# Gate projections moved into the latent attention: one PSUM bank for them, two instead of three for the q and k projections

## The chip, the cores and the metric

The kernel runs on one core of a Trainium2 chip. The metric is device time in microseconds (us) of one execution. Three executions of the kernel before took 2601.02, 2599.38 and 2598.16 us; the median is 2599.38 us.

## The reference, cut to what matters

One decoder layer over 16 meta tokens and 1024 real tokens of width 1024, in float32: a half feed-forward block, token mixing, another half feed-forward block. The change lies in token mixing:

```
fq, fk, fv, f_logit, c_q, c_kv, k_rope, gate_logit = split(u @ w_in)
o_fox = merge_heads(block_causal_attention(fq, fk, fv, log_f_cum)) @ w_branch_fox     # 8 heads of 64
q  = split_heads(rms_norm(c_q) @ mla_w_uq, 8)            # 8 heads of 96 (64 + 32 turned by rope)
kv = split_heads(rms_norm(c_kv) @ mla_w_ukv, 8)          # k_nope 64, v 64
q, k = rms_norm(q), rms_norm(concat(k_nope, k_rope))     # then rope on the last 32
o_mla = merge_heads(block_causal_attention(q, k, v)) @ w_branch_mla
g_fox, g_mla = split(sigmoid(gate_logit + b_gate))       # gate_logit: 1024 -> 2 x 1024
return (g_fox * o_fox + g_mla * o_mla) @ w_out
```

The gate logits need only `u`, which is there before either attention runs.

## The kernel before, in words

All tensors stand transposed: features on the 128 partitions, tokens along the free axis. A product that must be exact to float32 is made of three: each operand is split into a high part that TensorE takes at full rate (`F32R`) and the rest, and `mm3` (lines 71 to 75) issues high x high, low x high, high x low. ScalarE (ACT) makes the high parts, VectorE (DVE) or GpSimd (POOL) the rests.

The stages run one after the other: first feed-forward, forget gate, forgetting attention (`fox_attention_phase`), `latent_phase` (the compressed q and kv), `latent_attention_phase`, `gate_phase`, the output projection `wout` (`out_unit`), second feed-forward. Within a stage each engine has its own list of instructions, written out by hand and run in order; semaphores join them.

**Latent attention** (lines 2116 to 2619). Eight heads, two to a pair. While head h has its scores, exponentials and weighted sums made, head h+1 is prepared. A head has 14 steps (`NW`), one for each block of keys against up to 512 queries (`ST_UNITS`). The order on TensorE in step w is in `head` (lines 2476 to 2488): `products(w)` of the next head, `maxima`, `scores(w)`, `maxima`, `weigh(w-2)`, and then `prepare(w)` of the next head: `sums(w)`, `broadcast(w-1)`, `maxima`, and in the last step the turned maxima and the values. The first head has nothing to run beside: its preparation stands alone ahead of the others (lines 2493 to 2498), here called the prologue. The last head has no next head to prepare.

Preparation has six units u = 0 to 5 (`units`), in turn a q and a k projection for a third of the tokens. For unit u:

- step u: `products(u)` writes the projection into a PSUM bank of the ring `PROJ`; ACT squares it (L2286 for q, L2288 for k); `sums(u)` adds the squares (L2376, six records); DVE scales them (`mean_squares`, L2514); ACT takes Ln and Exp (L2295, L2297); POOL makes a Newton step (L2236 to L2242).
- step u+1: `broadcast(u)` (L2387) spreads the inverse roots, ACT copies them out (`rs`, L2303), and DVE's `scale(u)` reads the projection from its PSUM bank once more: L2525 for q, L2537 and L2538 for k. The semaphore `x_done` is raised by L2525 or L2538, and only then is the bank free.

The ring decides when a bank is used again. With three banks (`PROJ = bank[4:7]`, line 2159) `products(u)` waits from unit 3 on for unit u-3 to be scaled (line 2360). In the steps 8 to 13 two of the same banks serve the row maxima (`MAXB`), one the turned maxima (`MT`), two the values (`VB`).

**Gate stage** (`gate_phase`, lines 2622 to 2785). For each of eight tiles m of 128 features: four gate units (8 `mm3` each: fox and mla gate, two halves of 512 tokens) and four branch units (4 `mm3` each), each into a PSUM bank of its own. ACT turns the gate logits into sigmoids, DVE multiplies and adds. SP (SyncE's DMA queue) loads three blocks of 512 KB a tile (two of gate weights, one of branch weights), ACT and POOL split them. The stage begins with a load of the first block (L2649), its split on ACT (L2679) and on POOL (L2659). After the last tile the mixed result is split again (`u_hi`, `u_lo`), and `out_unit` goes on with the output projection.

Of the kernel before, what the change touches and what calls it, by code (L numbers as in the profile page):

```python
# [212 lines left out]
def ffn_phase(nc, g, s, block, tag, d, gain_col, tb, W, mem, ps, start):  # L213
# [5 lines left out]
    RING = 0 if first else 2 * KD  # L219
    if True:  # L220
# [138 lines left out]
        def _(sp):  # L359
# [83 lines left out]
            def start_from_product():  # L443
                sp.wait_ge(start.gates_ready, 8 * KD)
# [9 lines left out]
                for i in range(6, 2 * KD):  # L454
                    load_out(i)
                    if i == 11:
                        sp.wait_ge(start.added, KD)
                        save(0, slice(0, KD), 0)
                        sp.wait_ge(start.mixed_shut, 4 * KD)
                        load(0)  # L460
                        load(1)
# [339 lines left out]
        def _(pe):  # L801
# [105 lines left out]
            def out_unit(i):  # L907
                c, m = i // KD, i % KD
                if i < 3:
                    pe.wait_ge(start.gates_wlo, 3 * KD + i + 1)  # L910
                else:
                    pe.wait_ge(start.wlo, i - 2)
                if m == 0:
                    pe.wait_ge(start.mixed_lo, KD * (c + 1))
                if i >= 4:
                    pe.wait_ge(start.added, i - 3)
                wh, wl = start.w_slot(w_hi, i), start.w_slot(w_lo, i)
                for k in range(KD):
                    x = columns(META + 512 * c, 512)
# [544 lines left out]
def latent_phase(nc, g):  # L1464


    with ExitStack() as s:
# [7 lines left out]
        t1 = sb("t1", [P, 384])  # L1475
# [13 lines left out]
        def _(sp):  # L1489
# [3 lines left out]
            sp.dma_start(g.cos[NOPE:MLA_D, :], g.dram["cos"]).then_inc(const_in, 16)  # L1493
            sp.dma_start(g.sin[NOPE:MLA_D, :], g.dram["sin"]).then_inc(const_in, 16)
            sp.dma_start(g.sin[MLA_D:P, :], g.dram["sin_signed"]).then_inc(const_in, 16)
# [63 lines left out]
        def _(dve):  # L1559
# [8 lines left out]
            for c, (t0, n) in enumerate(C):  # L1568
                r = slice(NOPE, MLA_D)
                nc.vector.tensor_tensor(g.krope[r, t0:t0 + n], kr[r, t0:t0 + n], g.cos[r, t0:t0 + n],  # L1570
                                        ALU.mult).then_inc(kr_steps, 1)
                dve.wait_ge(kr_turned, c + 1)
                nc.vector.tensor_tensor(t1[r, 0:n], KR[c][r, 0:n], g.sin[r, t0:t0 + n], ALU.mult).then_inc(kr_steps, 1)
                dve.wait_ge(kr_steps, 3 * c + 2)
                nc.vector.tensor_tensor(g.krope[r, t0:t0 + n], g.krope[r, t0:t0 + n], t1[r, 0:n],
# [540 lines left out]
def latent_attention_phase(nc, g):  # L2116
# [20 lines left out]
    with ExitStack() as s:  # L2137
# [17 lines left out]
        w_head = [sb(f"w_head{i}", [P, UV + VD]) for i in range(2)]  # L2155
        bank = [s.enter_context(nc.psum_tensor(f"mla_bank{i}", [P, 512], F32)) for i in range(8)]
# [20 lines left out]
        ln_done, rden_done, o_done = sem("ln_done"), sem("rden_done"), sem("o_done")  # L2177
        block = s.enter_context(nc.Block())

# [23 lines left out]
        def _(sp):  # L2203
# [10 lines left out]

            def pair(p, last=False):
                if not last:
                    weights(p + 1, 0)
                maxima_rows(p, 1)
                if not last:
                    weights(p + 1, 1)  # L2220
                    maxima_rows(p, 2)
            weights(0, 0)
            weights(0, 1)
            maxima_rows(0, 0)
            over_pairs(sp, pair)

# [40 lines left out]
        def _(act):  # L2267
            def early(p, h, w):
# [10 lines left out]
                if w < NU:  # L2279
# [4 lines left out]
                    src = PROJ[w % 3]  # L2284
# [30 lines left out]

            def finish(p, h, c):
# [7 lines left out]
            def head(p, h, more=True):  # L2324
                for w in range(NW):
                    if more:
                        early(p, h + 1, w)
                    exponential(p, h, w)
                    if more:
                        late(p, h + 1, w)  # L2330
                    if w == FINISH_0:
# [4 lines left out]
            def pair(p, last=False):  # L2336
                head(p, 0)
                head(p, 1, more=not last)
            act.preload_act_table_set("natural_log_exp_and_others")
            for w in range(NW):  # L2340
                early(0, 0, w)
                late(0, 0, w)
            over_pairs(act, pair)
# [671 lines left out]
```

## Time and profile before

| | us |
|---|---|
| median of three runs | 2599.38 |
| the profiled execution, its own time | 2598.46 |
| its span, first to last instruction | 2596.3 |
| latent attention in it | 1189.6 to 1561.3 |
| gate stage in it | 1561.3 to 1832.4 |
| TensorE busy | 2433.0 (94% of the span) |

The difference of 2.2 us between the span and the execution's own time lies around the span. Every execution is profiled alike, instruction by instruction. PE is TensorE's matmul side and PEld its weight loads. Matmuls overlap in their pipeline: a record of 0.39 us may be followed by the next start 0.23 us later, so the rate is read from the starts. PEclk is the clock that TensorE was granted, as a share of 2.4 GHz; it has two levels, 1.0 (2.4 GHz) and 0.5 (1.2 GHz), and a number between them is a mean over a stretch. In a row of a window stand: the stretch; its length; for PE, PEld, DVE, ACT and POOL the busy time and, in brackets, the count of instructions; PEclk; the DMA engines' busy share; GB/s. A row of a timeline has start, duration, engine, line, operation, what it writes and reads, the shape, the count of merged records, and in square brackets the idle time before it and who ended it. A row of a group by line has the count, busy time and mean ns, then the idle time before it.

### The profile page before, as it was taken

What the parts mean: (1) busy time and instruction counts of PE and PEld (TensorE: products, weight loads), DVE (VectorE), ACT (ScalarE), POOL (GpSimd) and SP (SyncE); (2) the same over time, 40 slices, a digit from 0 to 9 for tenths busy, and PEclk for the clock granted to TensorE, in tenths of its full rate; (3) what the DMA queues carried; (4) which work ended last, traced back from release to release, by engine and by line L of the source; (5) the groups of instructions that cost most, each with busy time, mean ns of one, the idle gap of its engine ahead of it and who ended that gap; (6) DMA issues with size and microseconds to landing.
All of it is one profiled execution on the core that took longest, in us unless ns stands there. A gap on an engine that the chain in (4) does not pass through costs nothing. (4 is left out here: it accounts for less than half of the span.)

```text
span 2596.3 us, 37171 instructions
## 1 busy us (share of the span) xinstructions
PE 2433.0 (94%) x14204; PEld 2152.8 (83%) x14204; DVE 1418.0 (55%) x2006; ACT 948.2 (37%) x1578; POOL 557.8 (21%) x655
## 2 busy tenths in 40 slices
PE   6999999999959999978999998999998999999999
PEld 6899999999958888976777777888876888887887
DVE  7665655565456567544666662111466666655553
ACT  5333333333344445432444443111334333334332
POOL 0023300000023344231444444222310333000000
PEclk8999999999979999987998998999999999999999
DMA  4365632565230000010000002111433566326653
GB/s 183 121 209 196 209 114 95 214 227 188 101 130 1 26 26 0 1 33 7 7 7 4 3 1 81 48 49 41 163 113 104 180 221 232 133 87 255 211 197 111
DMA packets 125908, 281.13 MB, mean 108 GB/s; under 512 B 9456, under 2 KB 56432, under 8 KB 122432
## 3 DMA queue, kind: packets, MB, share of 16 engines
q1 hardware_dynamic: 125760, 279.10, 31.0%
q8 instruction: 99, 1.62, 0.3%
q14 instruction: 49, 0.40, 0.0%
HBM read 198.60 MB, written 80.33 MB: 107 GB/s over the span
## 5 line engine op out<-in xcount | busy, mean ns | idle before, releaser
L1068 DVE TENSOR_TENSOR f_w_lo<-f_rw,f_w_hi 128x1024 fp32r<-128x1024 f32 x154 | 203.1, 1319 | 218.7 <-ACT f_w_hi L590 218.6
L833 PE MATMUL f_ps<-u_hi,f_w_hi 128*128 128x260 f32 (+1 forms) x1056 | 283.9, 323 | 26.5 <-DVE f_w_lo L1068 13.6
L833 PE MATMUL f_ps<-u_hi,f_w_lo 128*128 128x260 f32 (+1 forms) x1056 | 282.4, 322 | 0.0
L833 PE MATMUL f_ps<-u_lo,f_w_hi 128*128 128x260 f32 (+1 forms) x1056 | 282.4, 322 | 0.0
L590 ACT CAST f_w_hi<-f_rw 128x1024 fp32r<-128x1024 f32 x154 | 161.3, 1047 | 165.1 <-PE f_ps L833 148.7
L833 PE MATMUL f_ps<-f_far_hi,f_w_hi 128*128 128x260 f32 (+1 forms) x792 | 211.8, 322 | 8.7 <-DVE f_ev L1084 8.7
L833 PEld LDWEIGHTS f_ps<-u_hi,f_w_hi 128*128 128x128 f32 x1056 | 178.0, 192 | 43.1 <-DVE f_w_lo L1068 15.4
L833 PE MATMUL f_ps<-f_far_lo,f_w_hi 128*128 128x260 f32 (+1 forms) x792 | 210.9, 321 | 0.0
L833 PE MATMUL f_ps<-f_far_hi,f_w_lo 128*128 128x260 f32 (+1 forms) x792 | 210.8, 321 | 0.0
L833 PEld LDWEIGHTS f_ps<-u_lo,f_w_hi 128*128 128x128 f32 x1056 | 177.7, 191 | 14.2
L833 PEld LDWEIGHTS f_ps<-u_hi,f_w_lo 128*128 128x128 f32 x1056 | 177.6, 191 | 14.1
L73 PE MATMUL f_ps<-u_hi,f_w_hi 128*128 128x512 f32 x384 | 151.5, 394 | 9.4 <-POOL f_w_lo L2659 9.4
L75 PE MATMUL f_ps<-u_lo,f_w_hi 128*128 128x512 f32 x384 | 151.1, 393 | 0.0
L74 PE MATMUL f_ps<-u_hi,f_w_lo 128*128 128x512 f32 x384 | 151.1, 393 | 0.0
L833 PEld LDWEIGHTS f_ps<-f_far_hi,f_w_hi 128*128 128x128 f32 x792 | 132.8, 191 | 19.9 <-issue 9.6
L833 PEld LDWEIGHTS f_ps<-f_far_lo,f_w_hi 128*128 128x128 f32 x792 | 132.5, 190 | 10.6
L833 PEld LDWEIGHTS f_ps<-f_far_hi,f_w_lo 128*128 128x128 f32 x792 | 132.4, 190 | 10.4
L2761 DVE TENSOR_TENSOR f_sg<-f_ps,f_sg 128x512 f32<-128x512 f32 x32 | 22.1, 692 | 212.2 <-PE f_ps L75 203.4
L2250 POOL TENSOR_TENSOR mla_p_lo<-mla_p,mla_p_hi 128x512 fp32r<-128x512 f32 (+4 forms) x112 | 105.6, 943 | 69.5 <-DVE mla_p_hi L2601 69.5
L73 PE MATMUL fox_bank<-u_hi,fox_w_hi 128*128 128x384 f32 (+1 forms) x288 | 98.6, 342 | 16.1 <-DVE fox_w_lo L2007 15.9
L636 ACT CAST f_w_hi<-f_rw 128x1408 fp32r<-128x1408 f32 x36 | 49.5, 1376 | 171.6 <-PE f_ps L858 136.8
L2659 POOL TENSOR_TENSOR f_w_lo<-f_gt_raw,f_w_hi 128x1024 fp32r<-128x1024 f32 x27 | 66.5, 2467 | 198.0 <-ACT f_w_hi L2679 198.0
(385 smaller groups left out, 5987.1 us busy)
## 6 DMA issues: line engine op xcount, KB each, us to landing
f_rw<-in_gu SPq DMA_DIRECT2D x88, 512.0 KB, 4.4
f_rw<-kept_dsum SPq DMA_DIRECT2D x32, 704.0 KB, 4.9
f_rw<-kept_hid SPq DMA_DIRECT2D x33, 520.0 KB, 5.7
f_rw<-in_down SPq DMA_DIRECT2D x24, 704.0 KB, 4.1
f_rw<-kept_hid SPq DMA_DIRECT2D x33, 512.0 KB, 5.5
f_gt_raw<-in_gate SPq DMA_DIRECT2D x24, 512.0 KB, 3.5
h_in<-in_wd SPq DMA_DIRECT2D x11, 1024.0 KB, 7.2
kept_dsum<-h_in SPq DMA_DIRECT2D x44, 256.0 KB, 3.1
```

The lines of the kernel that those rows point to most:

```text
L73: nc.tensor.matmul(out, w_hi, x_hi, start=first, stop=False)
L74: nc.tensor.matmul(out, w_lo, x_hi, start=False, stop=False)
L75: return nc.tensor.matmul(out, w_hi, x_lo, start=False, stop=last)
L590: nc.scalar.copy(slot(w_hi, st), src).then_inc(whi_done, 1)
L636: nc.scalar.copy(s_buf(near_hi, far_hi, w_hi, n), s_raw(n)).then_inc(shi_done, 1)
L833: last = nc.tensor.matmul(out[:, b, 0:N], w[:, c], u[:, b * N:(b + 1) * N], start=(j < 3 and k == 0 and i == 0), stop=(k == 3 and i == 2), ...
L1068: nc.vector.tensor_tensor(slot(w_lo, st), src, slot(w_hi, st).bitcast(F32), ALU.subtract).then_inc(wlo_done, 1)
L2250: nc.gpsimd.tensor_tensor(p_lo[:, w % 2, 0:n], p32[:, w % 2, 0:n], p_hi[:, w % 2, 0:n].bitcast(F32), ALU.subtract).then_inc(plo_done, 1)
L2659: nc.gpsimd.tensor_tensor(w_lo[:, j, :], raw[:, j, :], w_hi[:, j, :].bitcast(F32), ALU.subtract).then_inc(wlo_done, 1)
L2761: ins = nc.vector.tensor_tensor(sg[:, slot, :], bank[base + which][:, :], sg[:, slot, :], ALU.mult)
```

## The change

The gate projections leave `gate_phase`. In `latent_attention_phase` each head's preparation now makes the logits of four units (32 `mm3`, `GROUPS` places them: `gates(w, 0)` before `scores(w)`, `gates(w, 1)` after it, in all 14 steps). They go through one PSUM bank, `GATE`; ACT copies it to SBUF after each unit (`copy_logits`, in steps 3, 6, 10 and 13), SP stores it to DRAM (256 KB). SP loads two blocks of gate weights a head, ACT and DVE split them. `PROJ` becomes two banks, and the banks of `MT` and `VB` move with it. `gate_phase` keeps the branch products: SP reads the logits back (1 MB a tile), ACT makes the sigmoids from SBUF, DVE multiplies and adds, and the mixed result of each tile is split at once. To make room in SBUF, `krope`, `cos` and `sin` share the tile `turn`.

```diff
-        PROJ, BC = bank[4:7], bank[7]
+        PROJ, GATE, BC = bank[4:6], bank[6], bank[7]
-        MAXB, MT, VB = (bank[4], bank[7]), bank[5], (bank[6], bank[7])
+        MAXB, MT, VB = (bank[4], bank[7]), bank[4], (bank[5], bank[7])
...
+        GROUPS = {(w, x): 1 for w in range(14) for x in range(2)}
+        GROUPS.update({(2, 1): 2, (3, 1): 2, (4, 1): 2, (6, 1): 1, (11, 1): 2, (12, 1): 2, (13, 1): 0})
+        assert sum(GROUPS.values()) == 32
+        COPY_AT, HI_AT, LO_AT = (3, 6, 10, 13), {3: 2, 4: 3, 10: 0, 11: 1}, {4: 2, 5: 3, 11: 0, 12: 1}
+
+        def groups(w, x):
+            before = sum(n for at, n in GROUPS.items() if at < (w, x))
+            return range(before, before + GROUPS[w, x])
...
+            def load_gate(p, h, i):
+                upto(sp, logit_copied, 4, p, h - 1, 2 * i + 2)
+                sp.dma_start(gate_raw[i][:, :], g.dram["logit_w"][4 * p + 2 * h + i]).then_inc(gate_in[i], 16)
+
+            def store_logits(p, h, j):
+                upto(sp, logit_copied, 4, p, h, j + 1)
+                sp.dma_start(g.dram["logit"][2 * p + h, j // 2, :, half(j)], logit[j % 2][:, :]).then_inc(logit_out[j % 2], 16)
+
+            def around(p, h, more=True):
+                store_logits(p, h, 0)
+                store_logits(p, h, 1)
+                if more:
+                    load_gate(p, h + 1, 0)
+                store_logits(p, h, 2)
+                maxima_rows(p, h)
+                store_logits(p, h, 3)
+                if more:
+                    load_gate(p, h + 1, 1)
+
...
             weights(0, 0)
+            sp.dma_start(gate_raw[0][:, :], g.dram["logit_w"][0]).then_inc(gate_in[0], 16)
             weights(0, 1)
-            maxima_rows(0, 0)
+            sp.dma_start(gate_raw[1][:, :], g.dram["logit_w"][1]).then_inc(gate_in[1], 16)
+            around(0, 0)
...
+            def gate_split(p, h, x):
+                upto(act, gate_in[x // 2], 16, p, h, 16)
+                nc.scalar.copy(gate_hi[x // 2][:, half(x)], gate_raw[x // 2][:, half(x)]).then_inc(ghi_done, 1)
+
+            def copy_logits(p, h, w):
+                if w in COPY_AT:
+                    j = COPY_AT.index(w)
+                    upto(act, logit_ready, 4, p, h, j + 1)
+                    upto(act, logit_out[j % 2], 32, p, h, 16 * (j // 2))
+                    nc.scalar.copy(logit[j % 2][:, :], GATE[:, :]).then_inc(logit_copied, 1)
...
             def products(p, h, u):
-                out, w = PROJ[u % 3], w_head[h % 2]
+                out, w = PROJ[u % 2], w_head[h % 2]
                 if u == 0:
                     upto(pe, max_read, NM, p, h, 0)
+                    upto(pe, m_done, 1, p, h, 0)
                     pe.wait_ge(w_in[h % 2], 16 * (p + (h // 2 + 1)))
                 elif u == 1:
-                    upto(pe, m_done, 1, p, h, 0)
-                elif u == 2:
                     upto(pe, v_done, 2, p, h, -1)
                 else:
-                    upto(pe, x_done, NU, p, h, u - 2)
+                    upto(pe, x_done, NU, p, h, u - 1)
                 if is_q:
                     for k in range(2):
                         last = nc.tensor.matmul(out[:, 0:n], w[:, k * P:(k + 1) * P], g.cq[:, k, t0:t0 + n],
...
+            def gates(p, h, w, place):
+                for q in groups(w, place):
+                    i, c, k = q // 16, q // 8 % 2, q % 8
+                    if k == 0:
+                        upto(pe, logit_copied, 4, p, h, q // 8)
+                    if c == 0 and k % 4 == 0:
+                        upto(pe, glo_done, 4, p, h, 2 * i + k // 4 + 1)
+                    x, y = slice(k * P, (k + 1) * P), columns(META + 512 * c, 512)
+                    last = mm3(nc, GATE[:, :], gate_hi[i][:, x], gate_lo[i][:, x], g.u_hi[:, k, y], g.u_lo[:, k, y],
+                               k == 0, k == KD - 1)
+                    if k == KD - 1:
+                        last.then_inc(logit_ready, 1)
...
@@ -2479,9 +2560,11 @@
                         products(p, h + 1, w)
                     if more:
                         maxima(p, h + 1, w, 0)
+                        gates(p, h + 1, w, 0)
                     scores(p, h, w)
                     if more:
                         maxima(p, h + 1, w, 1)
+                        gates(p, h + 1, w, 1)
                     if shifted(p, h, w):
                         weigh(p, *shifted(p, h, w))
                     if more:
@@ -2494,7 +2577,9 @@
                 if w < NU:
                     products(0, 0, w)
                 maxima(0, 0, w, 0)
+                gates(0, 0, w, 0)
                 maxima(0, 0, w, 1)
+                gates(0, 0, w, 1)
                 prepare(0, 0, w)
             over_pairs(pe, pair)
             for w in range(NW - 2, NW):
...
+            def gate_rest(p, h, x):
+                i = x // 2
+                upto(dve, ghi_done, 4, p, h, x + 1)
+                nc.vector.tensor_tensor(gate_lo[i][:, half(x)], gate_raw[i][:, half(x)],
+                                        gate_hi[i][:, half(x)].bitcast(F32), ALU.subtract).then_inc(glo_done, 1)
...
+    @block.sync
+    def _(sp):
+        def load_w(n):
+            if n == 3:
+                sp.wait_ge(w_first_lo, 2)
+            elif n > 3:
+                sp.wait_ge(wlo_done, n - 3)
+            sp.dma_start(raw[:, n % 3, :], STACK[n]).then_inc(raw_in[n % 3], 16)
+
+        def load_logits(m):
+            if m >= 2:
+                sp.wait_ge(shut, 2 * (m - 1))
+            sp.dma_start(sg[:, m % 2, :, :], g.dram["logit"][m].rearrange("k p t -> p k t")).then_inc(lg_in[m % 2], 16)
+        load_w(0)
+        load_logits(0)
+        load_w(1)
+        load_w(2)
+        load_logits(1)
+        for m in range(KD):
+            load_w(m + 3)
+            if m + 2 < KD:
+                load_logits(m + 2)
+
+    @block.gpsimd
+    def _(pool):
+        for n in range(1, KD + 3):
+            pool.wait_ge(whi_done, n + 2)
+            nc.gpsimd.tensor_tensor(w_lo[:, n % 3, :], raw[:, n % 3, :], w_hi[:, n % 3, :].bitcast(F32),
+                                    ALU.subtract).then_inc(wlo_done, 1)
+
+    @block.scalar
+    def _(act):
+        def o_split(c, tiles):
+            for t in tiles:
+                nc.scalar.copy(o_hi[:, t, cut(c)], o_tile(t)[:, cut(c)]).then_inc(ohi_done, 1)
+
+        def w_split(n):
+            act.wait_ge(raw_in[n % 3], 16 * (n // 3 + 1))
+            if n >= 3:
+                act.wait_ge(ready, 4 * (n - 2))
+            nc.scalar.copy(w_hi[:, n % 3, :], raw[:, n % 3, :]).then_inc(whi_done, 1)
+
+        def sigmoids(m):
+            act.wait_ge(lg_in[m % 2], 16 * (m // 2 + 1))
+            for kind in range(2):
+                x = sg[:, m % 2, kind, :]
+                col = g.BG_COL + KD * kind + m
+                nc.scalar.activation(x, x, ACT.Sigmoid, bias=g.gains[:, col:col + 1]).then_inc(opened, 1)
+
+        def mixed_hi(m, c):
+            act.wait_ge(shut, 2 * m + c + 1)
+            nc.scalar.copy(g.u_hi[:, m, columns(META + 512 * c, 512)], o_tile(m)[:, cut(c)]).then_inc(uhi_done, 1)
+
+        o_split(0, range(0, PAIRS))
+        act.wait_ge(raw_in[0], 16)
+        for x in range(2):
+            nc.scalar.copy(w_hi[:, 0, cut(x)], raw[:, 0, cut(x)]).then_inc(whi_done, 1)
+        o_split(0, range(PAIRS, KD))
+        o_split(1, range(0, KD))
+        w_split(1)
+        sigmoids(0)
+        for m in range(KD):
+            w_split(m + 2)
+            if m + 1 < KD:
+                sigmoids(m + 1)
+            mixed_hi(m, 0)
+            mixed_hi(m, 1)
+        w_split(KD + 2)
+
+    @block.tensor
+    def _(pe):
+        for m in range(KD):
+            for u in range(4):
+                c, first = u // 2, PAIRS * (u % 2)
+                if m == 0:
+                    pe.wait_ge(w_first_lo, u % 2 + 1)
+                elif u == 0:
+                    pe.wait_ge(wlo_done, m)
+                if m >= 2:
+                    pe.wait_ge(scaled, 4 * (m - 2) + u + 1)
+                for k in range(first, first + PAIRS):
+                    if m == 0:
+                        pe.wait_ge(olo_done, KD * c + k + 1)
+                    last = mm3(nc, bank(m, u), w_hi[:, m % 3, k * P:(k + 1) * P], w_lo[:, m % 3, k * P:(k + 1) * P],
+                               o_hi[:, k, cut(c)], o_lo[:, k, cut(c)], k == first, k == first + PAIRS - 1)
+                last.then_inc(ready, 1)
+
+    @block.vector
+    def _(dve):
+        def o_rest(c, tiles):
+            for t in tiles:
+                dve.wait_ge(ohi_done, KD * c + t + 1)
+                nc.vector.tensor_tensor(o_lo[:, t, cut(c)], o_tile(t)[:, cut(c)], o_hi[:, t, cut(c)].bitcast(F32),
                                         ALU.subtract).then_inc(olo_done, 1)
-            split_lo(0, 2)
-            with pool.Fori(1, KD) as m:
-                for j in range(3):
-                    split_lo(m, j)
-            for j in range(3):
-                split_lo(KD, j)
+
+        def first_weights(x):
+            dve.wait_ge(whi_done, x + 1)
+            nc.vector.tensor_tensor(w_lo[:, 0, cut(x)], raw[:, 0, cut(x)], w_hi[:, 0, cut(x)].bitcast(F32),
+                                    ALU.subtract).then_inc(w_first_lo, 1)
+
+        def mixed_lo(m, c):
+            dve.wait_ge(uhi_done, 2 * m + c + 1)
+            x = columns(META + 512 * c, 512)
+            nc.vector.tensor_tensor(g.u_lo[:, m, x], o_tile(m)[:, cut(c)], g.u_hi[:, m, x].bitcast(F32),
+                                    ALU.subtract).then_inc(ulo_done, 1)
+
+        o_rest(0, range(0, 2))
+        first_weights(0)
+        o_rest(0, range(2, PAIRS))
+        first_weights(1)
+        o_rest(0, range(PAIRS, KD))
+        o_rest(1, range(0, KD))
+        for m in range(KD):
+            for c in range(2):
+                for kind in range(2):
+                    u = 2 * c + kind
+                    dve.wait_ge(ready, 4 * m + u + 1)
+                    dve.wait_ge(opened, 2 * m + kind + 1)
+                    x = sg[:, m % 2, kind, cut(c)]
+                    nc.vector.tensor_tensor(x, bank(m, u), x, ALU.mult).then_inc(scaled, 1)
+                dve.wait_ge(scaled, 4 * m + 2 * c + 2)
+                nc.vector.tensor_tensor(o_tile(m)[:, cut(c)], sg[:, m % 2, 0, cut(c)], sg[:, m % 2, 1, cut(c)],
+                                        ALU.add).then_inc(shut, 1)
+                if c:
+                    mixed_lo(m, 0)
+            mixed_lo(m, 1)
+    return ready, wlo_done, ulo_done, shut, scaled
...
             def out_unit(i):
                 if i < 3:
-                    pe.wait_ge(start.gates_wlo, 3 * KD + i + 1)
+                    pe.wait_ge(start.gates_wlo, KD + i)
                 else:
                     pe.wait_ge(start.wlo, i - 2)
-                if m == 0:
-                    pe.wait_ge(start.mixed_lo, KD * (c + 1))
                 if i >= 4:
                     pe.wait_ge(start.added, i - 3)
+                else:
+                    pe.wait_ge(start.gates_scaled, 4 * (KD - 2) + i + 1)
                 wh, wl = start.w_slot(w_hi, i), start.w_slot(w_lo, i)
                 for k in range(KD):
+                    if m == 0:
+                        pe.wait_ge(start.mixed_lo, 2 * k + c + 1)
                     x = columns(META + 512 * c, 512)
                     last = mm3(nc, start.bank(i), wh[:, k * P:(k + 1) * P], wl[:, k * P:(k + 1) * P],
                                g.u_hi[:, k, x], g.u_lo[:, k, x], k == 0, k == KD - 1)
```

## Rows read from the trace of the kernel before

**Rows 1.** The page: busy time of each engine.
```profile
PE 2433.0 (94%) x14204; PEld 2152.8 (83%) x14204; DVE 1418.0 (55%) x2006; ACT 948.2 (37%) x1578; POOL 557.8 (21%) x655
```
**Rows 2.** Windows: prologue, two heads, seven heads together, last head, gate stage.
```profile
1189.60:1234.15 44.55, 35.07 (x136) 24.54 (x136) 22.91 (x54) 12.01 (x33) 9.26 (x28) 0.68 0.05 14
1234.15:1274.31 40.16, 37.84 (x221) 30.59 (x220) 28.89 (x64) 17.79 (x48) 18.40 (x38) 0.97 0.01 1
1274.31:1319.88 45.57, 41.95 (x227) 34.56 (x226) 29.34 (x65) 19.27 (x50) 18.30 (x38) 0.89 0.02 5
1234.15:1537.62 303.47, 280.66 (x1567) 229.17 (x1566) 203.96 (x453) 133.46 (x347) 130.02 (x266) 0.93 0.01 4
1537.62:1561.30 23.68, 19.24 (x102) 15.27 (x101) 10.48 (x19) 10.36 (x21) 12.78 (x14) 0.99 0.01 1
1568.45:1574.60 6.15, 6.15 (x15) 4.84 (x16) 5.42 (x2) 6.15 (x7) 6.15 (x3) 0.53 0.57 171
1574.60:1832.41 257.81, 257.81 (x1139) 213.53 (x1138) 43.88 (x57) 51.12 (x66) 68.79 (x27) 1.00 0.14 45
```
**Rows 3.** The longest wait of TensorE in the seven heads: us, times, longest.
```profile
PE mla_bank L2418 <- DVE mla_mpart L2554: 9.2, 7, 1.6
```
**Rows 4.** Timeline of TensorE, gate stage at full clock.
```profile
1699.81 0.39 PE L73 MATMUL f_ps<-f_o_hi,f_w_hi 128*128 128x512 f32 x1
...
1700.95 0.39 PE L75 MATMUL f_ps<-f_o_lo,f_w_hi 128*128 128x512 f32 x1
```
**Rows 5.** Timeline of TensorE, steps 1 and 2 of the third head.
```profile
1323.79 0.81 PE L2376 MATMUL mla_bank<-ones,ksq 96*128 96x1 f32 x6
1324.46 0.91 PE L2387 MATMUL mla_bank<-ident,mla_r 128*128 128x128 f32 x6
1325.21 1.46 PE L2363 MATMUL mla_bank<-cq,mla_w_head 128*128 128x384 f32 x4
```
**Rows 6.** Timelines of DVE and of ACT at the same place.
```profile
1324.72 0.16 DVE L2514 TENSOR_SCALAR mla_ms<-mla_bank 128x3 f32<-128x3 f32 x1 [1.88 <-PE mla_bank L2376]
...
1326.01 0.62 DVE L2525 SCALAR_TENSOR_TENSOR mla_x<-mla_bank,gains,mla_rs 128x384 f32<-128x384 f32 x1 [0.64 <-ACT mla_rs L2303]
...
1324.92 0.21 ACT L2295 ACTIVATE mla_r<-mla_ms 128x3 f32<-128x3 f32 x1 [0.68 <-DVE mla_ms L2514]
1325.16 0.21 ACT L2297 ACTIVATE mla_r<-mla_r 128x3 f32<-128x3 f32 x1
1325.41 0.48 ACT L2303 COPY mla_rs<-mla_bank 128x384 f32<-128x384 f32 x1
```
**Rows 7.** Groups of DVE and ACT by line and form, the seven heads.
```profile
L2538 DVE SCALAR_TENSOR_TENSOR mla_x<-mla_bank,gains,mla_rs 64x384 f32<-64x384 f32 x14 | 8.5, 609 | 0.2
L2537 DVE TENSOR_TENSOR mla_x<-krope,mla_rs 32x384 f32<-32x384 f32 x14 | 7.8, 555 | 6.7 <-ACT mla_rs L2303 6.6
...
L2314 ACT ACTIVATE mla_p<-mla_bank 128x512 f32<-128x512 f32 x42 | 24.9, 594 | 23.8 <-PE mla_bank L2445 23.7
```
**Rows 8.** Timeline at the start of the prologue.
```profile
1189.61 0.82 SPq L2206 DMA_DIRECT2D mla_w_head<-in_mla  x2
1191.99 2.93 PE L2363 MATMUL mla_bank<-cq,mla_w_head 128*128 128x384 f32 x4 [5.00 <-DMA mla_w_head<-in_mla]
1195.49 0.83 PE L2376 MATMUL mla_bank<-ones,mla_sq 96*128 96x1 f32 x6 [0.58 <-ACT mla_sq L2286]
```
**Rows 9.** Timelines of ACT, POOL and TensorE at the start of the gate stage.
```profile
1564.93 1.04 ACT L2679 CAST f_w_hi<-f_gt_raw 128x1024 fp32r<-128x1024 f32 x1 [4.64 <-DMA f_gt_raw<-in_gate]
...
1566.05 4.69 POOL L2659 TENSOR_TENSOR f_w_lo<-f_gt_raw,f_w_hi 128x1024 fp32r<-128x1024 f32 x2 [7.60 <-ACT f_w_hi L2679]
...
1568.45 0.80 PE L73 MATMUL f_ps<-u_hi,f_w_hi 128*128 128x512 f32 x1 [9.45 <-POOL f_w_lo L2659]
```
**Rows 10.** The page: the gate products of DVE, and the loads of gate weights.
```profile
L2761 DVE TENSOR_TENSOR f_sg<-f_ps,f_sg 128x512 f32<-128x512 f32 x32 | 22.1, 692 | 212.2 <-PE f_ps L75 203.4
...
f_gt_raw<-in_gate SPq DMA_DIRECT2D x24, 512.0 KB, 3.5
```

More of the change, by code:

```diff
@@ L218, in ffn_phase @@
     SN = FP * P
-    RING = 0 if first else 2 * KD
+    RING = 0 if first else 3 * KD
     if True:
@@ L2336, in pair @@
             def pair(p, last=False):
-                head(p, 0)
+                head(p, 0, next_gate=not last)
                 head(p, 1, more=not last)
             act.preload_act_table_set("natural_log_exp_and_others")
+            gate_split(0, 0, 0)
+            gate_split(0, 0, 1)
             for w in range(NW):
                 early(0, 0, w)
+                copy_logits(0, 0, w)
                 late(0, 0, w)
+                gate_weights(0, 0, w)
             over_pairs(act, pair)
@@ L2592, in finish, with head @@
                                         rden[rows, :], ALU.mult).then_inc(o_done, 1)
-            def head(p, h, more=True):
+            def head(p, h, more=True, next_gate=True):
                 for w in range(NW):
@@ L2609, in pair @@
             def pair(p, last=False):
-                head(p, 0)
+                head(p, 0, next_gate=not last)
                 head(p, 1, more=not last)
+            gate_rest(0, 0, 0)
+            gate_rest(0, 0, 1)
             for w in range(NW):
@@ new lines, in gate_phase @@
+    sem = lambda n: g.semaphore("gt_" + n)
+    w_hi, w_lo, raw = [at(n).rearrange("p (a b) -> p a b", a=3) for n in ("w_hi", "w_lo", "gt_raw")]
+    o_hi, o_lo = [at(n).rearrange("p (a b) -> p a b", a=KD) for n in ("o_hi", "o_lo")]
+    sg = at("sg").rearrange("p (a b c) -> p a b c", a=2, b=2)
+    raw_in, lg_in = [sem(f"raw_in{i}") for i in range(3)], [sem(f"lg_in{i}") for i in range(2)]
+    whi_done, w_first_lo, wlo_done = sem("whi_done"), sem("w_first_lo"), sem("wlo_done")
+    ohi_done, olo_done, ready = sem("ohi_done"), sem("olo_done"), sem("ready")
@@ new lines, in gate_phase @@
+    opened, scaled, shut = sem("opened"), sem("scaled"), sem("shut")
+    uhi_done, ulo_done = sem("uhi_done"), sem("ulo_done")
+    o_tile = lambda t: (g.o_fox if t < PAIRS else g.o_mla)[:, t % PAIRS, :]
+    bank = lambda m, u: ps[2 * (m % 2) + u // 2][:, u % 2, :]
+    cut = lambda c: slice(512 * c, 512 * c + 512)
+    STACK = [g.dram["gate"][m] for m in range(KD)] + [g.dram["wout"][j] for j in range(3)]
+    @block.sync
[19 more added lines that the diff above has]
+                load_logits(m + 2)
@@ L2962, in layout @@
     branch = np.concatenate([a["w_branch_fox"][0], a["w_branch_mla"][0]])
-    gate_blocks, branch_blocks = _k_blocks(gates), _k_blocks(branch)
-    out["gate"] = np.stack([w for m in range(KD) for w in (gate_blocks[m], gate_blocks[KD + m], branch_blocks[m])])
+    out["gate"], gate_blocks = _k_blocks(branch), _k_blocks(gates)
+    out["logit_w"] = np.stack([gate_blocks[KD * kind + m] for m in range(KD) for kind in range(2)])
     out["wout"] = _k_blocks(a["w_out"][0])
```

219 lines of the change are left out of this document (53 added, 166 removed).

## The prediction, made before the result was known

> **What bounds the kernel now.** I read the page's busy times first. TensorE is busy 94% of the span and no other engine passes 55% [rows 1], so a product that moves costs the same wherever it runs, unless it fills an idle stretch there, or makes one. The question is therefore what TensorE does in the stage that receives the products. The windows answer it [rows 2]. The gate stage is full: from 1574.60 on TensorE has no idle time at a clock of 1.00, and six starts in a row lie 1.14 us apart from first to last [rows 4], 0.228 us a product. The seven heads that have a next head to prepare take 303.47 us together, 280.66 of them busy, at a clock of 0.93. So they hold 303.47 - 280.66 = 22.8 us of idle time, and 0.07 x 303.47 = 21.2 us lost to the half-rate level. What is left, 259.5 us, is work at full clock: 37.1 us a head, of a mean length of 43.35. The longest of the waits is that for the row maxima, 9.2 us [rows 3]. The prologue is the emptiest part: 44.55 us, 35.07 busy, clock 0.68.
>
> **What is removed and added.** Of the gate stage's products two thirds go: 8 heads x 32 x 3 = 768, at 0.228 us 175.1 us. The same 768 come back as 96 a preparation, 21.9 us in the prologue and in each of the seven heads. That cancels. All that counts is what the moved work covers and what the rest of the edit uncovers.
>
> **The ring of two banks.** This is the edit that I price highest. With three banks the products of unit u wait for unit u-3 to be scaled, a thing of a step ago. With two they wait for unit u-2, and scale(u-2) is the last thing of the step just ended: TensorE ends the step with broadcast(u-2), and its next instruction is products(u). Between them lie ACT's copy of the broadcast and DVE's scaling, and nothing else stands on TensorE to be done meanwhile; gates, scores and weighted sums are all queued behind the waiting products. The timeline of the third head has this very place [rows 5, 6]. The broadcast begins at 1324.46 and the next products at 1325.21. ACT's Ln and Exp end at 1325.37, its copy runs from 1325.41 to 1325.89, and DVE's L2525, which frees the bank, from 1326.01 to 1326.63. Under the new rule the products could not start before 1326.63, 1.42 us later than they did; with a release of some 0.1 us (the copy's end to L2525's start is 0.12) I take 1.5 us for a q unit. For a k unit the bank is freed by L2538 behind L2537, 0.61 + 0.56 us [rows 7] in place of 0.62, so 0.55 us more: 2.0 us with rounding. The units that wait are u = 2 (for q), 3 (for k), 4 (q) and 5 (k): 2 x 1.5 + 2 x 2.0 = 7.0 us a head. Bounds: from the broadcast's end only the copy (0.48), the release (0.12) and the scaling (0.62 or 1.17) must remain, 1.2 and 1.8 us, 6.0 a head; if DVE's cast of the exponentials and its low part of an earlier unit come in between, some 0.5 us more each time, 9.0. It can't be below nothing, since no instruction of this chain gets shorter. That the moved products lie beside the scores doesn't help: they are behind the wait.
>
> **What the moved work covers.** The waits of today (squares, Newton step, row maxima) are each within reach of a group of three products, 0.68 us, or of two groups; I let all 22.8 us of idle go, and the bound on the other side is that a third of it stays (the row maxima's reducing on DVE is per unit, and steps 8 and on have only one or two groups), 1 us a head.
>
> **The clock.** The first of the seven heads ran at 0.97 and lost 0.03 x 40.16 = 1.2 us, the second at 0.89 and lost 5.0 [rows 2]; the mean of seven is 3.0. The added products are dense, the added stalls empty, and they stand right behind the squares' sums (one column each) and the broadcast. I let these two balance and keep 3.0 us a head, with 1.2 and 5.0 as bounds.
>
> The Trainium skill (TensorE: Matmul & The Clock Gate, "A second HAM failure mode: psum-queue depth-cycling") says that a kernel cycling through PSUM banks left TensorE idle for so short a time between groups, and so often, that its clock kept falling and rising. It gives no price. That is this edit's pattern. By it every head would lose what the second one does, 5.0 us, and the total would be 14 us above my sum; by the first head's 1.2 us it would be 13 below.
>
> **The logit bank.** One bank means that the first product of the next unit waits for ACT's copy of the last, 0.59 us for 512 columns [rows 7] and two releases of 0.1. In steps 6 and 10 scores of 512 and 400 queries lie between (about 0.7 us) and cover it. In step 3 the scores are of 144 queries: 0.3 us open. ACT's added work (four copies, four half splits) is about 4.5 us a head on an engine busy 133 of 303 us, DVE's about 2.8 on one busy 204 [rows 2]; while TensorE's steps lengthen by 1.4 us and more each, both stay hidden. SP issues the logit stores and weight loads in the order of the steps; the rows of the maxima stand behind a store that waits for step 10, long past. Cost nothing; if that cover were gone, the first scores of a head would wait for a landing of some 2 us.
>
> **A head, then:** 37.1 + 21.9 + 7.0 + 0.3 + 3.0 = 69.3 us, against 43.35 + 21.9 = 65.25 for head and moved work before. That is 4.05 us more, and 28.4 us over seven. The last head (23.68 us [rows 2]) has no next head and stays.
>
> **The prologue.** Before: 44.55 us with 9.5 idle and 0.32 x 44.55 = 14.3 lost to the clock, so 20.8 of work [rows 2]. After: 2.4 us until the head's weights are there [rows 8], 20.8 + 21.9 of work, 7.0 of the same four stalls, 1.2 for the two half splits that ACT now does before its first square (whose sums began at 1195.49), 3 x 0.7 for logit copies with no scores beside them, 0.8 for turned maxima, and 5 for the clock (from 2, dense, to 10, as now): 61.2. Before with the moved work it is 44.55 + 21.9 = 66.45. So 5.2 us are gained; bounds 10 and nothing.
>
> **The gate stage.** It begins with half a block's split instead of a whole one on ACT (1.04 us) and POOL (from 1566.05; the product started at 1568.45) [rows 9]. The load is as long: 1564.93 + 0.6 + 0.7 (DVE in POOL's place, the 0.69 of L2761 [rows 10] as nearest row) and releases of 0.2 give 1566.4, 2 us earlier. But TensorE runs at 0.53 there until 1574.60 [rows 2], so of 2 us 1 is gained. Then 384 products, 87.5 us, 10.9 a tile. DVE has six instructions of 0.69 and two low parts of about 1 us a tile, 6.1 us; ACT less. SP loads 1 MB of logits and 0.5 MB of weights a tile; 512 KB landed in 3.5 us [rows 10], so 1.5 MB take 10.5 us one after the other: hidden by a hair, and overlapping loads made 171 GB/s [rows 2], 9 us. The mixed result's last low part is ready some 2.5 us after the last product, and 21 products of the output projection (4.8 us) don't need it. Cost nothing; the load bound is a rival below.
>
> **The sum:** 28.4 - 5.2 - 1.0 = +22 us. The profiled execution took 2598.46 us, 2.2 above its span of 2596.3, and the median 2599.38 is 0.9 above that. So 2621 us for the median.
>
> **Rivals.**
> - *Filling wins.* The stalls stay at their lower bound (6.0), the clock is granted nearly throughout (1.2), the prologue gains 10 and the gate stage's start 2: a head 37.1 + 21.9 + 6.0 + 0.3 + 1.2 = 66.5, seven of them +9, in all -3; if moreover the 37.1 us hide small gaps between dependent products that gates between them close, 2 us a head, -17: 2582 us. For it: 44 us of idle and lost clock are there to be had in the seven heads, 24 in the prologue. Against: the new wait stands where no filler does. This is the other side, and it decides once stall and clock together cost a head less than some 6.3 us, what idle and clock cost today.
> - *They cancel.* A head costs about 1 us more, prologue and gate start give 6 back: 2600 us.
> - *The clock falls at each stall* (5.0 a head) and the stalls reach 8: 37.1 + 21.9 + 8.0 + 0.3 + 5.0 = 72.3, +49 over seven; with -2 elsewhere 2646 us.
> - *The logits' loads bound the gate stage.* If 1.5 MB took 12.5 us a tile, 1.6 us x 8 more: 2634 us. Against it: the 171 GB/s.
>
> **Chances.** The forecast (2608 to 2634 of its own) 0.45, the clock's fall 0.14, the loads 0.07; cancelling 0.14; filling 0.20. The range goes from 2590 to 2645. A change of 0.2%, 5 us, is about what can be told from none: faster 0.20, same 0.12, slower 0.68.
>
> **What would show it.** In the profile after: TensorE's waits list L2363 and L2366 behind DVE's L2525 and L2538 (under their new lines), four in each head and in the prologue, 1.5 and 2.0 us long. The waits for `mpart` and `ksq` are gone. Head to head the distance is near 69 us; the prologue is near 61; the clock over the seven heads is near 0.95. The gate stage takes 95 us with no wait for a DMA in it. Wrong would be: no wait at the products, or one below 1 us; heads of 66 us or less; a clock of 0.99 in the heads; a gate stage above 100 us.

## The result: 0.65% slower, and the profile after

The changed kernel takes 2615.43 us (median of six, 2609.77 to 2621.18), the kernel before 2598.35 (six beside it, 2590.56 to 2601.02). The ratio is 1.0065, with a 95% interval from 1.0047 to 1.0083: 17 us slower, with 12 to 22 in the interval. Predicted were 22 us.

Windows of the changed kernel, in the order of [rows 2]: prologue, first two of the seven heads, the seven together, the last head up to the gate stage's first load, the first 5 us of the gate stage's products, and the rest of them.

```profile
1189.60:1248.69 59.09, 48.60 (x234) 36.58 (x235) 26.49 (x60) 18.20 (x44) 10.20 (x28) 0.92 0.15 50
1248.69:1316.03 67.34, 61.30 (x317) 50.35 (x315) 31.08 (x68) 22.82 (x56) 18.80 (x38) 0.95 0.12 37
1316.03:1384.01 67.98, 61.94 (x322) 51.16 (x321) 32.05 (x69) 23.96 (x58) 18.79 (x38) 0.95 0.11 35
1248.69:1730.62 481.93, 438.93 (x2235) 360.58 (x2234) 222.30 (x479) 165.42 (x400) 136.16 (x266) 0.93 0.10 32
1730.62:1758.90 28.28, 24.28 (x102) 20.44 (x101) 8.79 (x19) 10.36 (x21) 12.71 (x14) 0.76 0.03 10
1763.94:1769.20 5.26, 5.25 (x13) 4.15 (x14) 5.26 (x9) 5.26 (x11) 0.00 (x0) 0.52 1.03 417
1769.20:1853.48 84.28, 84.28 (x373) 69.75 (x372) 43.94 (x67) 36.56 (x43) 23.75 (x9) 1.00 0.35 127
```

Set against [rows 2] and with the moved products (21.9 us a preparation) taken out, the 20 us between the two spans lie as follows:

| | before | after | moved | difference | predicted |
|---|---|---|---|---|---|
| prologue | 44.55 | 59.09 | +21.9 | -7.4 | -5.2 |
| seven heads | 303.47 | 481.93 | +153.2 | +25.3 | +28.4 |
| last head, to the gate stage's load | 23.68 | 28.28 | | +4.6 | 0 |
| gate stage, load to first output product | 271.11 | 94.58 | -175.1 | -1.4 | -1.0 |
| everything behind | 763.89 | 762.72 | | -1.2 | 0 |

TensorE's longest waits in the latent attention of the changed kernel (total, times, longest) begin with two that were not there before. L2431 and L2434 are the q and the k products; L2610 and L2623 are DVE's scalings that free their banks.

```profile
PE mla_bank L2434 <- DVE mla_x L2623: 28.8, 16, 1.9
PE mla_bank L2431 <- DVE mla_x L2610: 19.7, 16, 1.3
PE mla_bank L2431 <- DMA mla_w_head<-in_mla: 5.1, 1, 5.1
PE mla_bank L73 <- ACT mla_logit L2371: 2.1, 4, 0.7
```

Sixteen each are two q and two k waits in each of eight preparations, 1.23 and 1.80 us on average. The waits for the row maxima [rows 3] and for the squares are gone from the list; in the kernel before the latter stood there as

```profile
PE mla_bank L2376 <- ACT ksq L2288: 6.0, 6, 1.1
```

The timelines of TensorE, ACT and DVE show one of the waits, between steps 1 and 2 of the first head. It is the place of [rows 5, 6] two heads earlier.

```profile
1254.40 0.91 PE L2468 MATMUL mla_bank<-ident,mla_r 128*128 128x128 f32 x6
1256.53 2.51 PE L2431 MATMUL mla_bank<-cq,mla_w_head 128*128 128x384 f32 x4 [1.22 <-DVE mla_x L2610]
1258.27 1.20 PE L73 MATMUL mla_bank<-u_hi,mla_gate_hi 128*128 128x512 f32 x1
1259.27 0.63 PE L74 MATMUL mla_bank<-u_hi,mla_gate_lo 128*128 128x512 f32 x1
...
1260.98 0.40 PE L74 MATMUL mla_bank<-u_hi,mla_gate_lo 128*128 128x512 f32 x1
...
1255.35 0.48 ACT L2349 COPY mla_rs<-mla_bank 128x384 f32<-128x384 f32 x1
...
1255.86 0.62 DVE L2610 SCALAR_TENSOR_TENSOR mla_x<-mla_bank,gains,mla_rs 128x384 f32<-128x384 f32 x1 [0.85 <-ACT mla_rs L2349]
```

The scaling ends at 1256.48 and the products start at 1256.53. The granted clock is 0.50 from 1257.0 to 1260.3, over most of these products and the next gate products: the same low x high product takes 0.63 us at 1259.27 and 0.40 at 1260.98. This is how the second half of the price is read, in records of one form that lengthen behind a wait.

In the gate stage no product waits for a load, though ACT does:

```profile
ACT f_sg L2786 <- DMA f_sg<-kept_logit: 20.5, 6, 3.5
```

Six of the eight tiles' logits came late for the sigmoids, by 3.4 us on average; TensorE's 84.28 us behind the start are all busy, so this stays covered. The stage's one wait of TensorE is at its start, 7.3 us for the first weights' low part.

### The profile page after: what moved, and what is told of

Read it like the earlier page. It is cut to its first block and busy times, and to the rows that moved or that the text cites. A ratio compares the mean times of both kernels' runs of the same rounds, so it can differ in the third digit from the quotient of the medians.

```text
span 2616.2 us, 37156 instructions
## 1 busy us (share of the span) xinstructions
PE 2435.0 (93%) x14204; PEld 2155.9 (82%) x14204; DVE 1423.7 (54%) x2052; ACT 967.5 (37%) x1619; POOL 507.2 (19%) x634
## 5 line engine op out<-in xcount | busy, mean ns | idle before, releaser
L1070 DVE TENSOR_TENSOR f_w_lo<-f_rw,f_w_hi 128x1024 fp32r<-128x1024 f32 x154 | 196.2, 1274 | 221.4 <-ACT f_w_hi L590 221.4
L73 PE MATMUL mla_bank<-u_hi,mla_gate_hi 128*128 128x512 f32 x256 | 125.4, 490 | 2.6 <-ACT mla_logit L2371 2.1
L2599 DVE TENSOR_SCALAR mla_ms<-mla_bank 128x3 f32<-128x3 f32 x48 | 7.7, 161 | 189.5 <-PE mla_bank L2457 189.5
L75 PE MATMUL mla_bank<-u_lo,mla_gate_hi 128*128 128x512 f32 x256 | 106.8, 417 | 0.0
L74 PE MATMUL mla_bank<-u_hi,mla_gate_lo 128*128 128x512 f32 x256 | 106.4, 416 | 0.0
L2360 ACT ACTIVATE mla_p<-mla_bank 128x512 f32<-128x512 f32 (+4 forms) x112 | 50.8, 453 | 125.6 <-PE mla_bank L2526 101.3
```

What stands on the lines that cost most here:

```text
L73: nc.tensor.matmul(out, w_hi, x_hi, start=first, stop=False)
L74: nc.tensor.matmul(out, w_lo, x_hi, start=False, stop=False)
L75: return nc.tensor.matmul(out, w_hi, x_lo, start=False, stop=last)
L1070: nc.vector.tensor_tensor(slot(w_lo, st), src, slot(w_hi, st).bitcast(F32), ALU.subtract).then_inc(wlo_done, 1)
L2360: nc.scalar.activation(p32[:, w % 2, 0:n], ST[w % 2][:, 0:n], ACT.Exp).then_inc(exp_done, 1)
L2599: nc.vector.tensor_scalar(ms[:, u % 2, :], PROJ[u % 2][:, SUM_AT:SUM_AT + 3], 4.0 if is_q else 4.0 / DK, 4 * DK * EPS if is_q else 4 * EPS ...
```

## The experiments

All times are medians of runs on one chip beside runs of the kernel before, with the ratio's 95% interval. The mean distance from head to head is over the seven heads that have a next head to prepare; for the kernel before, 43.35 us and 21.9 of moved work make 65.25.

**The changed kernel once more**, as a control.

> The changed kernel once more, on the same chip as the three others, so that they can be set against it: 2615 us (2608 to 2622) by every theory; the head to head distance 67.3 to 69 us, in each head two stretches at the half-rate clock in steps 2 to 5.

2616.42 us, ratio 1.0065 (1.0044 to 1.0085). Windows of its seven heads and of its last one:

```profile
1248.42:1723.05 474.63, 431.70 (x2236) 354.83 (x2234) 222.79 (x479) 165.27 (x400) 136.41 (x266) 0.95 0.10 33
1723.05:1746.50 23.45, 20.58 (x102) 16.58 (x101) 9.70 (x18) 9.78 (x21) 12.75 (x14) 0.93 0.03 12
```

The waits are the same to 0.1 us. The clock differs: this execution fell to the lower level exactly twice in each head; the one shown above had some longer falls on top, one of them in the last head. The last head, up to the gate stage's load at 1748.09, took 25.0 us here, 1.4 more than before. So the last head's 4.6 us are not in every execution of this kernel; what sets them off I have not settled. The execution profiled here is the fastest of its six (2607.41 us, median 2616.42), the one shown above lies near its median (2618.03, median 2615.43), so the clock's usual loss is nearer to the one above.

**One part alone: two banks in the kernel before.**

```diff
-        PROJ, BC = bank[4:7], bank[7]
+        PROJ, BC = bank[4:6], bank[7]
-        MAXB, MT, VB = (bank[4], bank[7]), bank[5], (bank[6], bank[7])
+        MAXB, MT, VB = (bank[4], bank[7]), bank[4], (bank[5], bank[7])
...
-                out, w = PROJ[u % 3], w_head[h % 2]
+                out, w = PROJ[u % 2], w_head[h % 2]
...
-                    upto(pe, x_done, NU, p, h, u - 2)
+                    upto(pe, x_done, NU, p, h, u - 1)
```

> The kernel before with one part of the change alone: the ring of the q and k projections has two PSUM banks instead of three (the sixth bank stands unused), the gate projections stay in the gate stage. Theory A: the same four waits a head as in the changed kernel, at least 1.2 and 1.8 us, with shorter steps around them, so that DVE's rope work is often late as well: 6 to 8 us a head, of which some 2 replace waits that are there now, and more time at the half-rate clock; 8 preparations: +45 us, 2630 to 2660 us. Rival B (the ring costs little, the moved work is what costs): within 5 us of the kernel before, 2594 to 2604.

2670.8 us, ratio 1.0276 (1.0252 to 1.0301): 71 us slower, more than I had allowed. Its waits, and its windows of prologue and seven heads:

```profile
PE mla_bank L2365 <- DVE mla_x L2537: 28.9, 16, 1.9
PE mla_bank L2362 <- DVE mla_x L2524: 19.7, 16, 1.3
```

```profile
1188.10:1247.61 59.51, 44.67 (x135) 31.13 (x136) 22.91 (x54) 12.27 (x33) 8.53 (x28) 0.50 0.04 11
1247.61:1602.94 355.33, 311.49 (x1567) 254.92 (x1566) 204.54 (x453) 136.71 (x347) 128.44 (x266) 0.84 0.01 4
```

The waits are those of the changed kernel to 0.1 us in all. So the ring alone makes them, and the moved work adds nothing to them. TensorE is idle for 6.3 us a head, within the 6 to 8 expected, and a head costs 50.76 us, 7.4 more than before. The clock is what I had under-priced: 0.16 x 355.33 = 56.9 us lost, 8.1 a head against 3.0 before. With 51.9 us in the heads, 15.0 in the prologue (at the lower level from end to end, and already when it began) and the same 4.6 in the last head, the 71 us are accounted for. The rival by which the ring is cheap, and the moved work's contention the cause, falls.

**The wait filled: gate products ahead of the projections.**

```diff
+        FILL = range(2, NU)
...
                 for w in range(NW):
+                    if more and w in FILL:
+                        gates(p, h + 1, w, 0)
                     if more and w < NU:
                         products(p, h + 1, w)
                     if more:
                         maxima(p, h + 1, w, 0)
-                        gates(p, h + 1, w, 0)
+                        if w not in FILL:
+                            gates(p, h + 1, w, 0)
                     scores(p, h, w)
```

and the same in the prologue; `GROUPS` becomes 2, 2, 2, 3 for place 0 of steps 2 to 5 and 1, 1, 1, 0 for place 1, step 1 gives one group up.

> The changed kernel, but in steps 2 to 5 of every preparation the first groups of gate products stand ahead of the head's own products on TensorE, two, two, two and three groups (1.37, 1.37, 1.37 and 2.05 us); the number of groups up to step 6 stays 15. Theory A, the bank ring: the products wait 1.2 (q) and 1.8 us (k) for the bank of two units ago, with nothing else to do; the groups fill that time, the waits at the two lines of the products fall from 48.5 us to under 10, the clock falls less often, heads take 60 to 62 us instead of 68.9: 2550 us, 2540 to 2565. Rival B, the moved products and their copies, splits and DMAs load ACT, DVE or SBUF: nothing of that changes, the waits only move behind other instructions: 2610 to 2620 us. Rival C, the clock falls by itself with this mix of work: heads lose the idle time but not the 4.8 us of clock: 2575 us.

2541.07 us, ratio 0.9772 (0.975 to 0.9795). The two banks, the copies, the splits and the DMAs of the changed kernel are all still there; only the order on TensorE differs, and 75 us go. The seven heads:

```profile
1250.34:1664.20 413.86, 407.54 (x2235) 335.40 (x2234) 222.94 (x479) 163.76 (x400) 136.76 (x266) 1.00 0.11 38
```

```profile
PE mla_bank L73 <- ACT mla_logit L2372: 5.3, 10, 1.0
...
PE mla_bank L2435 <- DVE mla_x L2630: 3.4, 8, 0.5
```

A head takes 59.1 us, a little less than the 60 to 62 expected. The q wait is gone, 0.4 us of the first k wait are left (8 of them, 3.4 us), and the clock is 1.00. Contention from the moved work, or a clock that falls by itself beside it, would each have kept a part of these 75 us, and did not.

**Scores ahead of the projections as well.**

```diff
                     if more and w in FILL:
                         gates(p, h + 1, w, 0)
-                    if more and w < NU:
+                    elif more and w < NU:
                         products(p, h + 1, w)
...
                     scores(p, h, w)
+                    if more and w in FILL:
+                        products(p, h + 1, w)
```

> As the run with the groups ahead of the products, but in steps 2 to 5 the scores of the current head stand ahead of the products as well (in the heads; the first preparation has no scores). Theory A: the cover of a k unit grows from 1.37 to about 2 us (scores of 272 and 144 queries 0.4 to 0.7 us, step 5 has 512), so that no wait for a bank is left: another 0.5 to 1 us a head less than with groups alone, unless the squares, now later, make the sums wait (0.5 us): 2540 to 2555. Rival B: 2610 to 2620. Rival C: 2575.

2543.75 us, ratio 0.9777 (0.9756 to 0.9798): not to be told from the run before it. The k wait shrank to one of 0.4 us, but the wait for the logit bank grew from 5.3 to 9.5 us:

```profile
PE mla_bank L73 <- ACT mla_logit L2372: 9.5, 10, 1.0
```

Step 3 of the first head shows why, first TensorE and then ACT:

```profile
1259.90 0.86 PE L2435 MATMUL mla_bank<-ckv,mla_w_head 128*64 128x384 f32 x2
1261.80 0.50 PE L73 MATMUL mla_bank<-u_hi,mla_gate_hi 128*128 128x512 f32 x1 [1.04 <-ACT mla_logit L2372]
...
1260.79 0.48 ACT L2335 ACTIVATE ksq<-mla_bank 64x384 f32<-64x384 f32 x1 [1.77 <-PE mla_bank L2435]
1261.18 0.57 ACT L2372 COPY mla_logit<-mla_bank 128x512 f32<-128x512 f32 x1
```

In ACT's list the copy of the logit bank stands behind the square of the same step's products. With the products moved behind the scores, square and copy come just as much later, and the next gate product, which needs the copy, waits 1.04 us a head where it waited 0.44. That uses up what the k wait gave back (0.41 us). What I expected of it (0.5 to 1 us a head less) failed, for a reason that none of the theories had.

**The two kinds of wait apart.** Both runs are the filled one with another `FILL`; in the steps left out of it the same groups stand behind the products.

```diff
-        FILL = range(2, NU)
+        FILL = (2, 4)        # q waits filled, k waits left
+        FILL = (3, 5)        # k waits filled, q waits left (the other run)
```

> The run with groups ahead of the products, but only in steps 2 and 4, where the products are a q unit's; in steps 3 and 5, where the wait was 1.8 us, the groups stand behind the products as in the changed kernel. It tells the two waits apart and the idle time from the clock. Theory A: two waits of 1.8 us come back, 3.6 us of idle a head, less 0.4 that is there already; and since the clock fell only after a stretch of sums, broadcast and a long wait, the clock falls again once or twice a head (1.7 us each): heads 64 to 66 us against 59.4, prologue 3 us more, 2575 to 2595 us. Rival C (any bank wait costs the clock alike): heads 65 us here and the same loss of clock in the run with the other two steps.

> The same with the groups ahead of the products in steps 3 and 5 only; the q waits of 1.2 us in steps 2 and 4 are left. Theory A: 2.4 us of idle a head and rarely a fall of the clock, since the empty stretch is 0.6 us shorter: heads 62 to 63.5 us, 2562 to 2575 us, less than half of what the k waits cost. Rival C: heads 64 us, 2578 us, with a fall of the clock for each wait.

With the k waits left 2584.16 us, ratio 0.9924 (0.9907 to 0.9941); with the q waits left 2571.33, ratio 0.9878 (0.9862 to 0.9894). The windows of the seven heads, first the one with the k waits, then the one with the q waits, each with its wait:

```profile
1254.14:1705.78 451.64, 424.60 (x2236) 348.31 (x2234) 222.95 (x479) 164.71 (x400) 136.74 (x266) 0.96 0.10 35
```

```profile
PE mla_bank L2435 <- DVE mla_x L2630: 28.8, 16, 1.9
```

```profile
1247.95:1686.07 438.12, 414.54 (x2236) 340.66 (x2234) 222.81 (x479) 164.09 (x400) 136.63 (x266) 0.99 0.11 35
```

```profile
PE mla_bank L2432 <- DVE mla_x L2617: 19.7, 16, 1.3
```

From the windows, a head each:

| | distance | idle | lost to the clock |
|---|---|---|---|
| all filled | 59.1 | 0.9 | 0 |
| q waits left (1.23 us) | 62.6 | 3.4 | 0.6 |
| k waits left (1.80 us) | 64.5 | 3.9 | 2.6 |
| both left (the control) | 67.8 | 6.1 | 3.4 |
| both left (the execution shown first) | 68.8 | 6.1 | 4.8 |

(Idle is length less busy, the clock's loss one minus the clock times the length, over seven. The loss comes from a clock of two digits and is good to 0.3 us. The trace's unrounded record of the clock gives 0.7 and 2.7 for the rows with one wait left: three falls in seven heads against ten.) In these executions the longer wait costs about four times as much clock as the shorter one, though it is only 1.5 times as long. That each wait costs the clock alike does not fit that. It is one profiled execution each, and the k waits differ from the q waits also in their step and in the products behind them; length alone was not varied.

In time the two are less far apart. By the ratios the q waits cost some 28 us over the filled kernel and the k waits some 40, each good to some 7 us. That is about 70% and not, as I expected, less than half, since most of what the q waits cost is idle time. Together they make 67 of the 76 us between the filled and the changed kernel.

**Three groups at the k wait, none behind the short scores.** The filled kernel with other numbers.

```diff
-        GROUPS.update({(1, 1): 0, (2, 0): 2, (3, 0): 2, (4, 0): 2, (5, 0): 3, (5, 1): 0, ...
+        GROUPS.update({(1, 1): 0, (2, 0): 2, (2, 1): 0, (3, 0): 3, (3, 1): 0, (4, 0): 3, (5, 0): 3, (5, 1): 0, ...
```

> The run with groups ahead of the products in steps 2 to 5, with other numbers of groups: two, three, three and three ahead of the products and none behind the scores in steps 2 and 3, so that the k wait of step 3 is fully covered and the logit bank's copy has a whole step's end to be made in. Theory A: the two waits left in each head, 0.41 us at the k products and 0.44 us at the first gate product behind the copy, go: 0.85 us x 8, 2534 us, 2528 to 2542, so just below or not to be told from 2541. Rival B: no difference, since other instructions set the pace of a step: 2541.

2531.33 us, ratio 0.9725 (0.971 to 0.974): faster than both kernels, by 2.75% than the one before and by 3.3% than the changed one (2531.33 over 2616.42, measured at different times, each beside its own runs of before). The seven heads:

```profile
1244.30:1649.31 405.01, 404.78 (x2235) 335.55 (x2234) 222.99 (x479) 163.80 (x400) 136.93 (x266) 1.00 0.12 39
```

TensorE is idle for 0.23 us of 405.01, so both waits went as expected, and a rival by which other instructions set the pace falls. A head is 57.9 us. In the seven heads no idle time is left for another order to fill; what small gaps may lie inside the busy time the records don't tell.

## Why the prediction was right

**Right in its main step.** The ring of two banks was named as the edit that decides, with four waits a head and their place. They are there, 16 and 16. Their size was 1.23 and 1.80 us instead of 1.5 and 2.0: I measured from where the products used to start, while the broadcast's last record still keeps TensorE busy for some 0.2 us of that. Idle time a head is (481.93 - 438.93)/7 = 6.1 us; 7.3 were predicted. The run with two banks alone, and the one with the waits filled, show the cause from both sides.

**The clock was under-priced.** I let dense gate products and empty stalls balance at 3.0 us a head. Measured are 4.8 in the execution shown (0.07 x 481.93/7) and 3.4 in the control (0.05 x 474.63/7). The run with two banks alone shows that both of my forces exist: without the gate products the ring costs 8.1 us of clock a head, with them 3.4 to 4.8. In the control they nearly did; in the execution shown, which is nearer to the median, the stalls won. I had cited the Trainium skill here (TensorE: Matmul & The Clock Gate, "A second HAM failure mode: psum-queue depth-cycling"), which says that short idle times between groups at the turn of a PSUM ring make the clock fall again and again. The traces agree: over the seven heads the clock was 0.93 with three banks, 0.84 with two, and 1.00 with two and the waits filled.

**The work of a head was over-priced.** I took 37.1 + 21.9 = 59.0 us; it is 481.93 - 43.0 - 33.7 = 405.2 over seven, 57.9, and the last run shows the same 57.9 with next to no idle time. Where the 1.1 us went stays open. Small gaps between dependent instructions that the busy time hides, and that the added products close, would be one place, as the first rival of the prediction had them. But they are not all of it: with two banks alone and no product added, the same sum gives (355.33 - 43.84 - 56.9)/7 = 36.4 us a head, so 0.7 of the 1.1 us were gone there already. These three errors are +1.8, -1.2 and -1.1 us a head, and cancel but for 0.5: a head was 68.85 us against 69.3. That they cancel is luck; the place of the waits was foreseen, the closeness of the sum was not earned.

**The idle time of before went**, as I had put it: no wait for row maxima or squares is left. That was worth 3.3 us a head, and the new wait cost more.

**The logit bank** was priced at 0.3 us a head in step 3. The list shows 2.1 us in four waits over all eight preparations, where 0.3 each would have made 2.4, but they lie elsewhere: three of them (1.8 us) are in the prologue, where I had put 3 x 0.7, and only one, of 0.3, in the seven heads. In the heads the copy was covered, and the term of 0.3 us a head was wrong.

**Prologue.** -7.4 us against -5.2. The clock's loss was as allowed (0.08 x 59.09 = 4.7 us against 5), the four stalls were 6.0 instead of 7.0, and of the 2.0 us for half splits and turned maxima the list of waits shows 0.3. Against that the work was more than my 20.8 + 21.9: I had charged the clock's 14.3 us to the whole length, though part of that was idle anyway, and so took too much off.

**Gate stage.** The first product came 5.04 us behind the load instead of 7.15, as predicted 2 us earlier, and ran at 0.52 at first, as predicted. The tiles' loads were closer than I thought (the sigmoids waited six times), and still covered.

**The rivals.** That filling wins was given 0.20. It did not, in this order of instructions. But the point that I had named for it, stall and clock together below 6.3 us a head, is exactly what the filled runs cross: 0.9 + 0 us, and they are 59 and 70 us faster than before. The gain of the change was there; it went behind a wait that stood ahead of it in TensorE's order. What I had not priced at all is the last head: 4.6 us in the execution shown, 1.4 in the control.

## What to carry to other kernels

Before a PSUM ring is shortened by a bank, find the last reader of the bank and ask what stands on TensorE between the instruction that starts that reader's chain and the next writer: if nothing does, the whole chain (here copy and scaling, 1.2 to 1.9 us) becomes a wait each time, and its clock comes on top. Filler work has to stand ahead of the waiting instruction, not behind it; the same products in another order made 75 to 85 us of difference here. The list of waits tells the two orders apart at once: 48.5 us at the two lines of the products in the one, 3.4 in the other.

## What the runs showed of the hardware

What a wait costs in clock rose faster than its length in the two executions that tell them apart: two waits of 1.23 us a head cost 0.6 us, two of 1.80 us cost 2.6 us. In the place shown above the wait stands right behind six one-column products and six of 128 columns; whether these have a part in it was not tested. With all of them filled the clock did not fall once in 405 us of the seven heads. The kernel before lost 3.0 us a head to the clock although no idle time behind a single releaser was long (the row maxima's longest was 1.6 us [rows 3]), so in that trace the clock fell with short waits alone. That they are the cause there was not tested. Why an execution falls for longer now and then stays open: the last head took 23.9 us instead of 19.3 (from its first scores to its last) in three of the nine profiles, those of the changed kernel, of the two banks alone, and of the one with the q waits left. The control had a shorter fall there.
